# A hybrid decoder layer: the period of the gate products rebuilt, loads moved on GpSimd, the samples' periods reordered, the first turns of the FFN's inputs around split scores

### Which function is being tuned?

```python
mod = silu(c) @ w_ada + b_ada                   # 6 parts: shift1, scale1, gate1, shift2, scale2, gate2
h = LN0(x) * (1 + scale1) + shift1
q, k, v, zu, zv = split(h @ w_in)               # 512, 128, 128, 512, 512
q, k = rotary(q), rotary(k)
A = sink_softmax(q k^T / 8, window 128) v       # 8 query heads, 2 key heads
u, gv = gelu(zu), LN(gelu(zv), sgu_g, sgu_b)
B = u * (tril(W_s) gv + b_s)
x = LN1(alpha * x + gate1 * concat(A, B) @ w_o)
h = LN0(x) * (1 + scale2) + shift2
x = LN2(alpha * x + gate2 * (silu(h @ w_gate) * (h @ w_up)) @ w_down)
# samples: the same, with cached keys and values of 128 positions, and shift, scale, gate for each sample
```

### What does the change do?

Period 3 gets an order of its own on TensorE, ScalarE, VectorE and GpSimd: the v projection, the gating, the values and the transposes of q and k stand between the two gate products, in other banks, and x of period 5 goes into a buffer of its own (`x5`). On GpSimd the parts of w_ada and of the FFN's weights are issued at other places of the periods. In the samples' period and the one behind it ScalarE and VectorE take their operations in another order, and in periods 14 to 17 the rotation stands between the two halves of the closing step (`TURNED_FIRST`). In periods 14 and 16 the scores of the first key tile (`keys(p, 0)`) are multiplied inside the output projection of the period before and those of the second behind the transposes; the third tile is turned through bank 5 and, in period 17, behind the u projection. The transposes of q and k wait for half of a closing step (`s_b6`) instead of all of it. Some waits change their order, and the product of the gating's bias has 128 rows instead of 64.

```diff
@@ -36,6 +36,8 @@
 PREP = {13: 0, 15: 1, 16: 2}
 PREP_FOR = {q: p for p, q in PREP.items()}
+
+TURNED_FIRST = (14, 15, 16, 17)
 HALF_B = [(0, 4), (4, 8), (8, NFH)]
...
@@ -257,6 +259,7 @@
         vrow = WA.take(D)[0:4, :]
         vsel = WA.take(512)[0:4, :].rearrange("p (v n) -> p v n", v=4)
         ring3 = WA.take(4096, BF16)
+        x5 = ring3[:, 0:2 * D].bitcast(F32)
...
@@ -370,7 +373,7 @@
                                                               sem("s_fa"), sem("s_rsf"), sem("s_y"))
         def xb(p):
-            return xinb[p % NXB]
+            return x5 if p == GATE_IN + 2 else xinb[p % NXB]
         def tb(p, c):
@@ -390,11 +393,11 @@
         def h2_bank(q):
-            return 1 if q < 3 else 4 + 2 * (SLOT_OF[q] % 2)
+            return 1 if q < 2 else 5 if q == 2 else 4 + 2 * (SLOT_OF[q] % 2)
         def gate_banks(c):
-            return {4: (5, 4), 5: (2, 3)}.get(c, (7, 5))
+            return {4: (2, 3), 5: (1, 2)}.get(c, (7, 5))
         def mod_bank(c):
@@ -416,6 +419,9 @@
             def load_x(p):
                 if p == NXB:
                     e.wait_ge(s_xn, 1)
+                elif p == GATE_IN + 2:
+                    e.wait_ge(s_adamm, ADA_NO[3])
+                    e.wait_ge(*ada_landed(5))
                 elif p > NXB:
                     e.wait_ge(s_txr, p - NXB)
                 e.dma_start(out=xb(p), in_=xsrc(p)).then_inc(d_xin[p % NXB], 16)
@@ -653,10 +659,29 @@
                             in_=cv[:, :, h * 64:(h + 1) * 64].rearrange("b j d -> j b d")).then_inc(d_cv, 16)
             for p in range(1, NPOS + 2):
                 a = p - 2
-                if p == 4:
+                if p == NPOS:
+
+                    e.wait_ge(s_zu, NQ)
+                    load_down(*WD[0], d_wd[0])
+                if p == NPOS + 1:
+
+                    e.wait_ge(s_txr, NQ)
+                    load_piece(wub, w_up, 1, d_wub)
+                    load_down(*WD[1], d_wd[1])
+                if p == GATE_IN:
+                    terms_gv(p)
+                    gate_values(p)
+                    terms_close(a)
+                    terms_x(p + 2)
                     load_ada(7)
-                    load_ada(8)
-                if p in (5, 6, 7):
+                    x1_gain(a)
+                    continue
+                if mixed(a):
+                    terms_close(a)
+                if p in (GATE_IN + 1, SMP):
+
+                    x1_bias(a - 1)
+                if p in (4, 5, 6, 7):
                     load_ada(p + 4)
                 if p == 12:
@@ -668,23 +693,15 @@
                     e.wait_ge(s_adamm, ADA_NO[11])
                     load_piece(wgb, w_gate, 0, d_wgb)
+                if p == 15:
                     load_piece(wub, w_up, 0, d_wub)
+                if p == 16:
                     load_piece(wgb, w_gate, 1, d_wgb)
-                if p == NPOS:
-
-                    e.wait_ge(s_zu, NQ)
-                    load_down(*WD[0], d_wd[0])
-                if p == NPOS + 1:
-
-                    e.wait_ge(s_txr, NQ)
-                    load_piece(wub, w_up, 1, d_wub)
-                    load_down(*WD[1], d_wd[1])
                 if mixed(a):
-                    terms_close(a)
                     x1_gain(a)
                 if p < NPOS:
                     terms_gv(p)
-                if mixed(a):
+                if mixed(a) and p != SMP - 1:
                     x1_bias(a)
                 if p == SMP - 1:
                     modulate_input()
@@ -728,6 +745,8 @@
                         e.wait_ge(s_ada, ADA_NO[c - 1] - (c % 2 if n == 0 else 0))
                         if n:
                             e.wait_ge(s_gl, p)
+                    elif c == 5 and n:
+                        e.wait_ge(s_tsg, p - 1)
                     for k in range(8):
                         ins = e.matmul(out=bank(gate_banks(c)[n]), lhsT=siluTe[:, grp, k, :], rhs=wa[:, k, :],
                                        start=(k == 0), stop=(k == 7))
@@ -745,11 +764,11 @@
             def transpose_x(p, half):
                 if half == 0:
+                    if p - 1 in ADA_IN:
+                        e.wait_ge(s_ada, ADA_NO[ADA_IN[p - 1][-1]])
                     e.wait_ge(s_xn, p + 1)
                     if p > 1:
                         e.wait_ge(s_gl, p - 1)
-                        if p - 1 in ADA_IN:
-                            e.wait_ge(s_ada, ADA_NO[ADA_IN[p - 1][-1]])
                 elif p > 1:
                     e.wait_ge(s_gu, p - 1)
                 for c in range(4 * half, 4 * half + 4):
@@ -763,10 +782,10 @@
                 return ins
             def project_qkv(p):
-                e.wait_ge(s_xa, xa_count(p))
-                e.wait_ge(s_xd, p + 1)
                 if p == SMP:
                     e.wait_ge(s_xp, 1)
+                e.wait_ge(s_xd, p + 1)
+                e.wait_ge(s_xa, xa_count(p))
                 if p:
                     project(0, 512, bank(0))
                 else:
@@ -785,18 +804,17 @@
                 project(1280, 512, bank(5)).then_inc(s_zv, 1)
             def project_u(p):
-                e.wait_ge(s_rot, p + 1)
                 if p == 1:
                     e.wait_ge(d_win[2], 16)
                 project(768, 512, bank(0)).then_inc(s_zu, 1)
             def transpose_qk(p):
-                e.wait_ge(s_rot, p + 1)
                 if p > 2:
-                    e.wait_ge(s_txr, p - 2)
+                    e.wait_ge(s_b6, p - 2)
                 elif p:
                     e.wait_ge(s_kT, p)
+                e.wait_ge(s_rot, p + 1)
                 for j in (4,) if p == 0 else (4, 0, 1, 2, 3):
                     ins = e.transpose(out=bankbf(6)[:, j * 128:(j + 1) * 128], in_=qkb[:, j * 128:(j + 1) * 128], identity=ident[:])
                 ins.then_inc(s_kTp, 1)
@@ -809,7 +827,7 @@
                     ins = e.transpose(out=bankbf(7)[:, n * 128:(n + 1) * 128], in_=ckb[:, r * 8 + n, :], identity=ident[:])
                 ins.then_inc(s_kTcp, 1)
-            def mask(n, mk):
+            def mask(n, mk, last):
                 table = mask_once if mk < 2 else mask_sb
                 for half in range(2):
@@ -818,19 +836,22 @@
                         out = bank(1 + 2 * kvh + n).rearrange("p (g q) -> p g q", g=4)
                         ins = e.matmul(out=out[:, :, half * 64:(half + 1) * 64], lhsT=table[r, mk % 2, half, :],
                                        rhs=ident[r, r].unsqueeze(1).broadcast_to([64, 4, 64]), start=False, stop=(half == 1))
-                        if half and mk % 2:
+                        if half and last:
                             ins.then_inc(s_sc, 1)
+            def keys(p, n):
+
+                t = tile_of(p)
+                for kvh in range(2):
+                    r = slice(kvh * 64, (kvh + 1) * 64)
+                    e.matmul(out=bank(1 + 2 * kvh + n), lhsT=qkT[r, (t - 1 + n) % 2, 512:640], rhs=qkT[r, t % 2, 0:512],
+                             start=True, stop=False)
+
             def scores(p):
+                if p == 1:
+                    e.wait_ge(d_mask, 32)
                 e.wait_ge(s_kT, p + 1)
-                if p > 1:
-                    e.wait_ge(s_tsg, p - 1)
-                else:
-                    e.wait_ge(d_mask, 32)
-                if p - 1 in PREP:
-                    e.wait_ge(s_h2d, PREP[p - 1] + 1)
-                t = tile_of(p)
                 if p == SMP:
                     e.wait_ge(s_kTc, 2)
@@ -842,16 +863,13 @@
                             r = slice(kvh * 64, (kvh + 1) * 64)
                             e.matmul(out=bank(2 + 2 * kvh)[:, s * 32:(s + 1) * 32], lhsT=kTc[r, s, :], rhs=qTs[r, s, :],
                                      start=True, stop=True)
-                    mask(0, 1)
+                    mask(0, 1, True)
                     return
-                for n in range(2):
-                    for kvh in range(2):
-                        r = slice(kvh * 64, (kvh + 1) * 64)
-                        e.matmul(out=bank(1 + 2 * kvh + n), lhsT=qkT[r, (t - 1 + n) % 2, 512:640], rhs=qkT[r, t % 2, 0:512],
-                                 start=True, stop=False)
-                mask(0, 0 if t == 1 else 2)
-                mask(1, 3)
+                keys(p, 0)
+                keys(p, 1)
+                mask(0, 0 if p == 1 else 2, False)
+                mask(1, 3, True)
             def values(p):
@@ -903,28 +921,31 @@
                 ins.then_inc(s_sg, 1)
             def transpose_mix(p):
-                e.wait_ge(s_tsg, p)
-                if 1 < p < NPOS - 1:
-                    e.wait_ge(s_txr, p - 1)
                 if p + 1 in ADA_IN:
                     c = ADA_IN[p + 1][-1]
                     e.wait_ge(s_ada, ADA_NO[c] - (1 if c // 2 in (2, 5) else 0))
                 if p + 1 in KEYS_IN:
                     e.wait_ge(s_kTc, KEYS_IN[p + 1] + 1)
+                if 1 < p < NPOS - 1:
+                    e.wait_ge(s_txr, p - 1)
+                e.wait_ge(s_tsg, p)
                 for c in range(8):
```

(105 more changed lines are left out.)

### What did one profiled run look like?

One profiled execution on the slowest core, in us unless ns is written; L12 is line 12 of the kernel. 1 busy time (PEld: TensorE's weight loads), 2 busy tenths in 40 slices (PEclk: granted clock), 3 DMA queues, 4 the chain that ended last, 5 costly groups with the idle time before them and its releaser, 6 DMA issues.

```text
span 856.5 us, 15491 instructions; the slowest of 8 cores (846.5 to 856.5 us)
## 1 busy us (share of the span) xinstructions
PE 779.3 (91%) x5219; PEld 437.6 (51%) x5219; DVE 429.0 (50%) x907; ACT 334.2 (39%) x582; POOL 259.1 (30%) x353
## 2 busy tenths in 40 slices
PE   2747789989999888989999999999999999999995
PEld 0323345554555454555556654665466546654872
DVE  5224277777667677524374426532753175316416
ACT  2236369898778878423103300340034103310210
POOL 5122168778676757530010001100100010001001
PEclk9999999999899899999999999999999999999998
DMA  9999969981349991899342003200230023001201
GB/s 147 163 172 187 152 105 184 194 177 56 113 105 190 198 187 69 166 221 189 66 147 75 1 1 128 95 2 1 102 121 2 1 80 117 1 1 74 75 2 49
DMA packets 49365, 88.03 MB, mean 103 GB/s; under 512 B 8804, under 2 KB 31460, under 8 KB 49256
## 3 DMA queue, kind: packets, MB, share of 16 engines
q0 software_dynamic: 34944, 37.62, 31.5%
q1 hardware_dynamic: 14344, 49.42, 17.4%
HBM read 106.30 MB, written 20.32 MB: 148 GB/s over the span
## 4 chain that ended last, share of the span: by engine, by line
PE 64%; DMA 8%; POOL 8%; issue 8%; DVE 6%; ACT 4%; another core or an unknown queue 1%; DVEq 0%; POOLq 0%; ACTq 0%; SPq 0%
PE ps L991 18%; PE ps L968 17%; PE ps L964 17%; DMA W<-w_in 5%; PE ps L762 4%; PE ps L929 2%; PE ps L732 2%; POOL RX L593 1%; DMA RX<-xs 1%; POOL rstd L555 1%; POOL RX L598 1%; DMA RX<-xp 1%; ACT RX L1235 1%; DMA x1d<-RX 1%
## 5 line engine op out<-in xcount | busy, mean ns | idle before, releaser
L1230 ACT ACTIVATE sg<-ps 128x384 f32<-128x384 f32 (+1 forms) x132 | 62.2, 472 | 328.9 <-PE ps L964 328.9
L1508 DVE TENSOR_TENSOR RH<-sg,ps 128x384 bf16<-128x384 f32 (+1 forms) x132 | 70.0, 531 | 173.7 <-PE ps L968 130.7
L991 PE MATMUL ps<-W,RH 128*128 128x512 bf16 x704 | 152.9, 379 | 0.0
L762 PE MATMUL ps<-W,RH 128*128 128x512 bf16 (+1 forms) x552 | 121.6, 372 | 13.5 <-DMA W<-w_in 9.1
L991 PEld LDWEIGHTS ps<-W,RH 128*128 128x128 bf16 x704 | 68.8, 98 | 82.4
L553 POOL TENSOR_SCALAR rsP<-mvP 128x1 f32<-128x1 f32 x17 | 14.7, 862 | 291.7 <-DVE mvP L1317 285.3
L968 PE MATMUL ps<-RH,RX 128*128 128x384 bf16 (+1 forms) x528 | 93.0, 320 | 0.0
L964 PE MATMUL ps<-RH,RX 128*128 128x384 bf16 (+1 forms) x528 | 92.5, 319 | 0.5 <-DVE RH L1508 0.5
L968 PE MATMUL ps<-RH,WA 128*128 128x384 bf16 (+1 forms) x528 | 91.9, 317 | 0.0
L964 PE MATMUL ps<-RH,WA 128*128 128x384 bf16 (+1 forms) x528 | 91.9, 317 | 0.0
L762 PEld LDWEIGHTS ps<-W,RH 128*128 128x128 bf16 x552 | 54.3, 102 | 66.9 <-issue 24.7
(11 more groups left out here) (173 smaller groups left out, 985.7 us busy)
## 6 DMA issues: line engine op xcount, KB each, us to landing
RR<-x1d SPq DMA_DIRECT2D x24, 512.0 KB, 3.3
RX<-w_ada POOLq DMA_DIRECT2D x11, 1024.0 KB, 24.7
x1d<-RX SPq DMA_DIRECT2D x17, 512.0 KB, 6.8
yp<-RR SPq DMA_DIRECT2D x15, 512.0 KB, 2.6
RX<-xp SPq DMA_DIRECT2D x12, 512.0 KB, 6.9
xa<-x1d SPq DMA_DIRECT2D x10, 512.0 KB, 5.1
W<-w_down POOLq DMA_DIRECT2D x2, 2048.0 KB, 28.0
WA<-w_gate POOLq DMA_DIRECT2D x1, 2816.0 KB, 28.2
```

What stands on the lines that cost most here:

```text
L762: ins = e.matmul(out=out[:, 0:w], lhsT=hT[:, k, :], rhs=w_in_sb[:, k, c0:c0 + w], start=(k == 0), stop=(k == 7))
L991: ins = e.matmul(out=bank(b + half), lhsT=hidT[:, f, t * 128:(t + 1) * 128], rhs=wd_sb[:, f, half * 512:(half + 1) * 512], start=(f == 0), ...
L1230: e.activation(out=sg[:, (f % 2) * 384:(f % 2) * 384 + N], in_=bank(2 * (f % 2))[:, 0:N], func=AF.Silu).then_inc(s_si, 1)
L1508: e.tensor_tensor(out=hidT[:, f, 0:N], in0=sg[:, (f % 2) * 384:(f % 2) * 384 + N], in1=bank(2 * (f % 2) + 1)[:, 0:N], op=ALU.mult).then_in ...
```

### How long did it take before?

| | before |
|---|---|
| time, median of 3 (range) | 855.43 us (853.08 to 857.48) |
| profiled execution | 858.05 us; span of its slowest core 856.5 us, cores 846.5 to 856.5 us |
| PE busy | 779.3 us (91%) |
| DVE, ACT, POOL busy | 429.0 us (50%), 334.2 us (39%), 259.1 us (30%) |
| mean granted TensorE clock, slowest core | 0.978 |

### What did the forecast say?

TensorE was taken as the bound in the mixer's steady periods, with the change acting elsewhere. Terms 8 + 4 + 1.5 - 1 = 12.5 us faster gave 843 us, 8 times in 10 between 835 and 851.5.

### What happened to the run time?

Slower: a run takes 1.3% more time than it did.

The changed kernel takes 866.63 us (median of 4 runs, 864.12 to 868.88), where the kernel before, run again beside it, takes 856.45. The ratio is 1.0126 with a 95% interval of 1.0107 to 1.0144: 10.8 us slower by the ratio, where 12.5 us faster was forecast. The profiled execution took 864.12 us.

What follows compares the result with a forecast made beforehand.

Steps and rivals of the forecast that it cites:

- the rotation moves ahead in part: Periods turning around the FFN's first inputs: rotation partly earlier, within the 4 us counted of 6.6 us waits and slow clock.
- late closing steps as the way to the slower side: Period 3's closing steps delay x1 and the transposes' bank, period 4 waits: 5 us or more back, 857; slower 0.06.
- Split scores and the other bank: Periods turning around the FFN's first inputs: evacuation no longer holds the scores; 4 us counted of 6.6, rotation included.
- Period 3: Work placed between the gate products and earlier rotation shorten TensorE's idle time and slow clock; 8 us counted of 9.6.
- the x of period 5: Period 5's x comes later and out of new buffer space; 1 us taken back from the gain.
- The samples' periods: Waits of 0.6 to 1.5 us in the samples' periods that reordering can remove in part; 1.5 us gain counted.
- The moved loads of weights: Moved loads shorten issue time between GpSimd's operations, but TensorE is rarely behind it; 0 us counted.

### Why was the prediction wrong?

It forecast 843 us, 12.5 faster, and gave 8 chances in 10 to 835 to 851.5 us; the change is 1.26% slower, 866.63 against 856.45 us. Taken point by point:

- **The main cause of the slowdown.** In periods 14 to 17 the change puts VectorE's rotation of q and k between the two halves of its closing step. The rotation waits for ScalarE's copy of the projection (1.97 us in period 15, 4.47 us in period 17), and the second half, whose input is there, now stands behind that wait. In period 15 its last operation started 0.7 us ahead of the rotation before and starts 3.55 us behind the rotation's start now. Late with it come GpSimd's terms, ScalarE's normalisation of x1 and all that queues behind it, and VectorE's own attention output. TensorE then waited 3.8 us for a GELU in period 15. With this order alone undone the ratio went from 1.0126 to 1.0016, about 9.4 us of the 10.8. With this order alone put into the kernel before, the cores without a lowered clock took 15.7 us longer in the profiled execution and 17.1 over all six executions. The prediction called the same move a help ("the rotation moves ahead in part"): the step failed because it followed the rotation to its one reader on TensorE and not the second half to its readers. It did name late closing steps as the way to the slower side, but those of period 3, with period 4 paying and 857 us at the end; to a slower kernel it gave 6 in 100.
- **Split scores and the other bank** were counted at 4 us. The mechanism showed: the scores' wait of 3.3 us for the evacuation is gone, and the output projection of period 14, which took 5.17 us at a low clock on one core and 4.29 on another, takes 1.9 us for each half. The size was too large: with the closing step's order put back, periods 14 to 17 take 48.1 us where the kernel before takes 50.6, so 2.5 us for these two and all else that the change does there.
- **Period 3** was counted at 8 us. By the start of period 4's transposes it gave 6.1. TensorE's waits for the second gate product's weights, for the gates and before the transposes of q and k, 2.65, 1.12 and 3.07 us on the core looked at, became 0, 0.68 and 0.95, and the second gate product, 5.30 us at a low clock before, takes 1.89 for each half. Right in mechanism, a quarter less in size: 1.6 us of the old waits stayed, and the output projection got a new one of 1.30 us for ScalarE's copy.
- **What the gain of period 3 would meet** was counted as 1 us for the x of period 5. The x that came late was that of period 6. The change moved a bias of x1 from period 3 to period 4; SyncE's queue is in order and held the store that waits for this bias ahead of the load of x, so the load started at 120.5 us though its buffer was free about 7 us earlier. VectorE waited 4.8 us for it, its rotation was late, and the stretch from period 4 to 5 grew by 3.9 us. With the load issued first, that stretch took 2.0 us less and the three periods behind it 1.0. The prediction had not looked at what a bias that is off TensorE's path releases.
- **The samples' periods** were counted as a gain of 1.5 us and lost 3.4. The prediction took the reordering of ScalarE and VectorE as the only effect. GpSimd's bias had moved too, from period 8 to 9, where its 2.4 us product and the gain behind it fell on VectorE's two writes of the rotated q and k; these took 2.39 and 2.37 us instead of 0.24 on five of eight cores. With the bias back in period 8 they took 0.23 us and the stretch from period 8 to 10 fell from 34.9 to 30.6 us, 0.9 less than before the change.
- **The moved loads of weights** were counted at nothing. Behind period 3 TensorE waits for a transfer of weights once on one of eight cores, 1.0 us; in the kernel before it was also once on one core, 0.7 us. The loads were not moved back alone.
- **Added up**, with the rotation's place, the late load of x and the late bias all undone, the rest of the change gains: ratio 0.9945 (0.9919 to 0.9972), about 4.7 us. The forecast of 12.5 was too high even for the parts that work. What is left over stands at the end: from period 17 to the FFN's fourth input that kernel takes 50.3 us where the kernel before takes 47.7. TensorE waits 3.0 us there for the exponentials, which stand behind GpSimd's gain of x1 and terms. Against the start of period 17's transposes, ScalarE's normalisation of x1 starts 2.0 us later than in the kernel before (1.2 us behind it, where it was 0.8 ahead), and the exponentials 2.0 us later too (8.8 instead of 6.8), on all eight cores. That points at the normalisation's new place behind the GELU; putting it back was not tried.

### What carries over to other kernels?

When an operation is moved ahead on an in-order engine, ask whether its inputs are there at the new place: what it overtakes waits for its inputs as well, and that work's readers, not the moved operation's, set the price. Before work that is off the bottleneck is moved, list what its semaphore releases in every queue, the store and load queue too, because a gain further up only lasts if the next input starts earlier with it. And where GpSimd works on large tiles, look for short VectorE operations with both inputs in SBUF at the same moment.

### What did the runs show of the hardware?

- A VectorE operation of 0.24 us with two inputs in SBUF lasted 2.39 us beside a GpSimd product that reads SBUF, until the end of it (193.67 to 196.06 against 193.60 to 195.97 us), and the next one to the end of the next product. Two operations of VectorE with one input in PSUM that began inside such a product in period 17 (326.48 and 327.32 us, inside 326.16 to 328.52) kept their 0.67 and 0.69 us. The Trainium skill, SBUF — State Buffer, Who interferes with whom, says that a DVE instruction with two SBUF inputs contends with a GpSimd instruction that reads SBUF, and its section Summary: rules for kernel authors that the second one to issue is blocked until the first finishes; this trace agrees. Two operations that take 0.5 us together elsewhere were followed by a 4.66 us wait of TensorE.
- The wait has a second price: the projection behind it took 3.62 us where it takes 1.89 at full clock. The granted clock was 1.00, its 2.4 GHz level, in the 2.8 us of products before TensorE stood idle for 4.66 us, and 0.50, its 1.2 GHz level, while that projection ran.
- Whether the operations meet depends on the core: two cores of eight escaped with the same program, and their stretch from period 8 to 9 was 15.6 and 14.9 us where the median is 18.7.
